# Moving a recurrent scan's first four slots one matmul group later, past the start of the query-key strip

## The chip, the cores and the metric

The kernel is one program on one core of a Trainium2 chip. The metric is the device time of a run in microseconds (us), and lower is better. Each engine of the core (TensorE, VectorE, ScalarE, GpSimd and SyncE) works through its own list of instructions in the order in which the program wrote them, and the engines meet through semaphores: an instruction may wait until a counter has reached a value, and whatever stands behind it on the same engine waits too.

## What is computed

The reference is one transformer block: a gated linear recurrence (the mixer), cross-attention to a memory, a gated feed-forward layer and the norms around them. The change touches the mixer. Cut to what matters (the gates and the stabilising maximum `m` are left short):

```python
proj = xn @ w_in                                  # 1024 tokens x 1024 features
qk, v, o, g = split(proj)                         # 4 heads; q, k 128 wide, v, o 256 wide
qk = silu(causal_dwconv(qk, conv_w))              # four taps along the tokens
def step((C, n, m), (q, k, v, i, f)):             # one chunk of one head
    w_intra, w_inter, decay, wa, m_t = weights(i, f, m)
    s   = (q @ k.T) * w_intra
    num = s @ v + w_inter * (q @ C)
    den = sum(s) + w_inter * (q @ n)
    h   = num / max(abs(den), exp(-m_t))
    C, n = decay * C + (wa * k).T @ v, decay * n + sum(wa * k)
h = head_rmsnorm(h, norm_g) * sigmoid(o)
x = x + h @ w_out
```

## The kernel before

**Strips and groups.** The big products run in strips of 256 weight columns. A strip is loaded by DMA, ScalarE rounds it into a high part `WH` (L944), VectorE subtracts that from the raw weights to get the low part `WL` (L1778), and TensorE multiplies with three matmuls for each pair of tiles: high by high, low by high, high by low (L2100, L2101, L2102). A strip falls into groups, `r` = 0, 1, 2, ...; a group of the strips used here is 24 matmuls of 512 columns or 48 of 256, ends in one PSUM bank, and has an evacuation. After the first head, each head `h` = 1, 2, 3 has the strips `("qk", h)`, `("v", h)`, `("o", h)` with four groups each, then `("wo", h - 1)` with sixteen.

**Slots.** The recurrence of head `h - 1` is computed between the groups of head `h`. It goes through 8 chunks of 128 tokens in 11 slots, p = 0 to 10. A table `PARTS`, keyed by strip and group, says which slots stand in front of which group, and every engine reads it in its own loop: before its share of a group it does its share of the slot. Slot p works on three chunks at once. It opens chunk p, it forms the output of chunk p - 1 and carries the state on, and it finishes chunk p - 3:

- TensorE: first, from slot 3 on, two transposes of `hs`, the scaled output of chunk p - 3 (L2225); then the transpose of k and the scores (L2242, L2243); then the products with v, with the state `Cst` and for the new state (L2258, L2260, L2262; chunk p - 1, so from slot 1 on).
- ScalarE: the weights `wT` and `wi` from exponentials (L977, L978), the scaled keys `ks` (L980), the squares of `hs` (L990) and, from slot 3 on, the high part `YH` of what is finished (L997).
- VectorE: mask and scores (`wT`, L1492 and L1496), the scaled queries `qs` (L1501), the state `Cst` (L1509 or L1512), the divisor (L1515 to L1517), the output `hs` (L1522), then, from slot 2 on, the norm's factor on the `hs` of chunk p - 2 (L1526) and, from slot 3 on, gain and gate (`yf`, L1537).
- GpSimd: the norm's factor itself (L833, L837), and the low part `YL` (L842).

**What a slot of TensorE waits for.** TensorE's slot p >= 3 begins with `pe.wait_ge(s_hn, e + 1)`: the transposes of chunk p - 3 need VectorE's L1526, which stands at the end of VectorE's share of slot p - 1. It also needs the `yf` (L1537) of slot p - 1's finished chunk, where there is one.

**What stands between the slots on VectorE.** Its loop over the groups does, for group `r` of strip n: the slot's share; in groups 1 and 2 one half of the low part of the next strip's weights (L1778); and then the group's evacuation. For a query-key group that is the convolution, read from the bank: a first tap (L1708), three more (L1711), in the groups 2 and 3 with three short ones for the halo (L1715), a copy of the new halo (L1721), and the finishing product of the group before (L1546). ScalarE makes a tanh of each convolution (L1104) ahead of its share of the next slot. For a value group the evacuation is ScalarE's (L1124); VectorE then only finishes the fourth query-key group, at value group 0.

```python
for n in range(NF):                                  # VectorE
    for r in range(ngroups(n)):
        run_parts(n, r, todo)                        # the slot's share
        ...
        if NGROUPS[kind] == 1 or r in (1, 2):        # half of WL of strip n + 1, L1778
        ...
        evac(n, r)
```

TensorE's loop is `run_parts(n, r, todo)` and then `group(n, r)`. The last head's slots stand in later strips, in lines that the change leaves alone.

Of the kernel before, what the change touches and what calls it, by code (L numbers as in the profile page):

```python
# [16 lines left out]
def build_block(nc, x, mem, norm_mix, norm_x, norm_ffn, norm_mem, norm_final, a_w_in, a_conv_w, a_gate_b,  # L17
# [44 lines left out]
    for n, r in GROUPS:  # L62
        kind = STRIPS[n][0]
# [29 lines left out]
    def part(kind, h, r, what):  # L93
        PARTS.setdefault((AT[kind, h], r), []).append(what)
# [4 lines left out]
    NP = TT + 3  # L99
    for h in range(1, H):  # L100
        for p in range(NP):
            kind, r = ("qk", p) if p < 4 else ("v", p - 3) if p < 7 else ("o", p - 7)
            part(kind, h, r, ("scan", h - 1, p))
    part("o", H - 1, 3, ("memnorm", 0, None))
    part("wo", H - 2, 3, ("memturn", 0, None))
# [2455 lines left out]
```

## Time and profile before

| what | value |
| --- | --- |
| time of the runs, median of 3 | 1367.91 us (1367.72 to 1368.07) |
| time of the profiled execution | 1367.47 us |
| its span, first to last instruction | 1365.6 us |
| TensorE, matmuls | busy 1353.0 us, 99% of the span |
| TensorE, weight loads | busy 1148.9 us, 84% |
| VectorE | busy 957.6 us, 70% |
| ScalarE | busy 512.7 us, 38% |
| GpSimd | busy 200.6 us, 15% |
| mean granted clock of TensorE | 0.998 |

Matmuls are pipelined: one of 512 columns is shown as 0.39 us long, while the next one starts 0.23 us after it. So the busy time of TensorE hides short standstills, and they have to be read from the distance between starts. The scan's slots in question lie, for the three heads, in the stretches from 86 to 145 us, 189 to 248 us and 292 to 351 us.

### The profile page before, as it was taken

The page shows a single profiled execution, that of the slowest core. Times are in us where ns is not written, and L with a number is a line of the kernel's source. Part 1 is how long each engine was busy: PE and PEld are TensorE (multiplying, and loading weights), DVE is VectorE, ACT ScalarE, POOL GpSimd, SP SyncE. Part 2 cuts the span into 40 slices and gives each one's busy share as a digit, 9 for nine tenths or more (in the row PEclk, how much of TensorE's full clock was granted, in tenths as well). Part 3 has the DMA queues.
Part 4 walks back from the last instruction along what each step waited for, and adds up shares of the span by engine and source line. Part 5 has one row for each costly group of instructions (what it writes and reads, how often), then busy time and mean ns, then how long its engine had stood idle before and what let it go on. Part 6 is the DMA issues. An engine that isn't in the chain of part 4 may idle for free.

```text
span 1365.6 us, 18090 instructions
## 1 busy us (share of the span) xinstructions
PE 1353.0 (99%) x6795; PEld 1148.9 (84%) x6795; DVE 957.6 (70%) x1666; ACT 512.7 (38%) x913; POOL 200.6 (15%) x224
## 2 busy tenths in 40 slices
PE   8999999999999999999999999999999999999998
PEld 8889889889889988888888888888888888888886
DVE  7767467467488875454687966777777777877876
ACT  7323313313335553122345523444344435322225
POOL 3002202202203000000023000000000004545441
PEclk9999999999999999999999999999999999999999
DMA  5211111111223211010033233144434447989803
GB/s 188 62 62 57 52 31 52 58 31 45 95 69 126 86 60 45 18 62 32 31 125 107 78 116 116 55 154 162 169 133 153 147 161 271 331 280 333 333 31 124
DMA packets 110040, 158.56 MB, mean 116 GB/s; under 512 B 6561, under 2 KB 68097, under 8 KB 109953
## 3 DMA queue, kind: packets, MB, share of 16 engines
q1 hardware_dynamic: 109952, 157.39, 33.4%
q8 instruction: 55, 0.90, 0.3%
q14 instruction: 33, 0.26, 0.1%
HBM read 114.89 MB, written 42.48 MB: 115 GB/s over the span
## 4 chain that ended last, share of the span: by engine, by line
PE 90%; DVE 5%; issue 1%; ACT 1%; DMA 0%; SPq 0%; POOL 0%; POOLq 0%; ACTq 0%; DVEq 0%
PE PS L2100 14%; PE PS L2102 14%; PE PS L2101 14%; PE PS L2453 9%; PE PS L2454 9%; PE PS L2452 9%; PE PS L2484 5%; PE PS L2486 5%; PE PS L2485 5%; DVE WL L1778 1%; DVE acc L1711 1%; PE PS L2258 1%; PE PS L2260 1%; PE PS L2262 1%; PE PS L2165 1%
## 5 line engine op out<-in xcount | busy, mean ns | idle before, releaser
L2100 PE MATMUL PS<-XH,WH 128*128 128x512 f32 (+1 forms) x480 | 186.0, 387 | 0.0
L2102 PE MATMUL PS<-XH,WL 128*128 128x512 f32 (+1 forms) x480 | 180.3, 376 | 0.0
L2101 PE MATMUL PS<-XL,WH 128*128 128x512 f32 (+1 forms) x480 | 180.2, 375 | 0.0
L1695 DVE TENSOR_TENSOR xT<-PS,xT 128x512 f32<-128x512 f32 x128 | 87.6, 688 | 44.2 <-PE PS L2102 43.9
L2102 PEld LDWEIGHTS PS<-XH,WL 128*128 128x128 f32 x480 | 90.3, 188 | 16.6
L2100 PEld LDWEIGHTS PS<-XH,WH 128*128 128x128 f32 x480 | 90.4, 188 | 16.0 <-issue 0.4
L2101 PEld LDWEIGHTS PS<-XL,WH 128*128 128x128 f32 x480 | 90.5, 188 | 15.5
L2100 PE MATMUL PS<-YH,WH 128*128 128x512 f32 x256 | 101.4, 396 | 0.0
L2102 PE MATMUL PS<-YH,WL 128*128 128x512 f32 x256 | 99.8, 390 | 0.0
L2101 PE MATMUL PS<-YL,WH 128*128 128x512 f32 x256 | 99.7, 389 | 0.0
L1919 DVE TENSOR_TENSOR xT<-PS,xT 128x512 f32<-128x512 f32 x104 | 70.4, 688 | 40.1 <-PE PS L2486 39.3
L902 POOL TENSOR_TENSOR W2A<-raw,W2A 128x512 fp32r<-128x512 f32 x20 | 29.1, 1456 | 385.0 <-ACT W2A L1293 385.0
L2100 PE MATMUL PS<-WH,XH 128*128 128x256 f32 x256 | 74.2, 290 | 0.2 <-issue 0.2
L2102 PE MATMUL PS<-WH,XL 128*128 128x256 f32 x256 | 72.4, 283 | 0.0
L2101 PE MATMUL PS<-WL,XH 128*128 128x256 f32 x256 | 72.4, 283 | 0.0
L1856 DVE TENSOR_TENSOR U<-PS,U 128x512 f32<-128x512 f32 x50 | 33.5, 689 | 53.7 <-PE PS L2454 53.7
L1778 DVE TENSOR_TENSOR WL<-raw,WH 128x1024 fp32r<-128x1024 f32 x54 | 65.8, 1227 | 2.2 <-ACT WH L944 2.2
L2452 PE MATMUL PS<-XH,WA 128*128 128x512 f32 x160 | 62.2, 389 | 0.0
L2454 PE MATMUL PS<-XH,WA 128*128 128x512 f32 x160 | 62.2, 389 | 0.0
L2452 PE MATMUL PS<-XH,WB 128*128 128x512 f32 x160 | 62.2, 389 | 0.0
L2454 PE MATMUL PS<-XH,WB 128*128 128x512 f32 x160 | 62.2, 389 | 0.0
L1856 DVE TENSOR_TENSOR SG<-PS,SG 128x512 f32<-128x512 f32 x50 | 33.5, 687 | 34.3 <-PE PS L2454 32.6
(413 smaller groups left out, 3492.1 us busy)
## 6 DMA issues: line engine op xcount, KB each, us to landing
forms_hi<-HS SPq DMA_DIRECT2D x56, 256.0 KB, 2.3
raw<-in_f_w_up_dram SPq DMA_DIRECT2D x11, 1024.0 KB, 5.9
rawE<-in_f_w_gate_dram SPq DMA_DIRECT2D x10, 1024.0 KB, 5.8
raw<-in_f_w_down_dram SPq DMA_DIRECT2D x40, 256.0 KB, 3.9
forms_lo<-U SPq DMA_DIRECT2D x32, 256.0 KB, 2.3
XH<-forms_hi SPq DMA_DIRECT2D x16, 512.0 KB, 7.3
raw<-in_a_w_in_dram SPq DMA_DIRECT2D x7, 1024.0 KB, 5.1
XL<-forms_lo SPq DMA_DIRECT2D x12, 512.0 KB, 8.2
```

Source lines behind the costliest of these rows:

```text
L1695: v.tensor_tensor(xt, PS[:, g % NB, :], xt, ALU.add).then_inc(s_fd, 1)
L1778: last = v.tensor_tensor(WL[:, (n + 1) % 2, at], raw_of(n + 1)[:, at], WH[:, (n + 1) % 2, at].bitcast(F32), ALU.subtract)
L1919: v.tensor_tensor(x, bank_of(g, which), x, ALU.add).then_inc(s_ee, 1)
L2100: mm(dst, wh, xh, start=(k == 0), stop=False)
L2101: mm(dst, wh, xl, start=False, stop=False)
L2102: last = mm(dst, wl, xh, start=False, stop=(k == len(tiles) - 1))
L2452: mm(bank, w[:, i, 0, at], xh[:, kk, :], start=start, stop=False, skip_group_check=True)
L2453: mm(bank, w[:, i, 0, at], xl[:, kk, :], start=False, stop=False, skip_group_check=True)
L2454: last = mm(bank, w[:, i, 1, at], xh[:, kk, :], start=False, stop=stop, skip_group_check=True)
L2484: mm(bank, w[:, i, 0, at], xh[:, u, :], start=start, stop=False, skip_group_check=True)
L2485: mm(bank, w[:, i, 0, at], xl[:, u, :], start=False, stop=False, skip_group_check=True)
L2486: last = mm(bank, w[:, i, 1, at], xh[:, u, :], start=False, stop=stop, skip_group_check=True)
```

## The change

Only the place of the slots changes. Before, slots 0 to 3 stand in front of query-key groups 0 to 3, value group 0 has none, and slots 4 to 6 stand in front of value groups 1 to 3. After, query-key group 0 has none, slots 0 to 2 stand in front of query-key groups 1 to 3, and slots 3 to 6 in front of value groups 0 to 3. Slots 7 to 10 stay in front of the four groups of strip o. It holds for three of the four heads' scans (the loop over h = 1, 2, 3).

```diff
     NP = TT + 3
     for h in range(1, H):
         for p in range(NP):
-            kind, r = ("qk", p) if p < 4 else ("v", p - 3) if p < 7 else ("o", p - 7)
+            kind, r = ("qk", p + 1) if p < 3 else ("v", p - 3) if p < 7 else ("o", p - 7)
             part(kind, h, r, ("scan", h - 1, p))
```

## Rows read from the trace of the kernel before

**Rows 1.** The page: busy us of TensorE's matmuls, share of the span

```profile
PE 1353.0 (99%) x6795; PEld 1148.9 (84%) x6795; DVE 957.6 (70%) x1666; ACT 512.7 (38%) x913; POOL 200.6 (15%) x224
```

**Rows 2.** Waits of TensorE from 86 to 360 us: total, times, longest

```profile
PE PS L2225 <- DVE hs L1526: 0.8, 3, 0.3
```

**Rows 3.** Chain of waits, 194.9 to 210 us: start, us, what

```profile
195.40 0.76 DVE acc L1708
...
208.99 0.36 DVE hs L1526
```

**Rows 4.** Timeline of TensorE, second head: start, us, line, tiles, [idle before]

```profile
189.38 0.27 PE L2242 MATMUL PS<-ident,QK 128*128 128x128 f32 x1
...
189.95 0.39 PE L2101 MATMUL PS<-XL,WH 128*128 128x512 f32 x1
...
195.20 0.27 PE L2242 MATMUL PS<-ident,QK 128*128 128x128 f32 x1
...
201.87 0.27 PE L2242 MATMUL PS<-ident,QK 128*128 128x128 f32 x1
...
208.50 0.39 PE L2101 MATMUL PS<-XL,WH 128*128 128x512 f32 x1
208.73 0.39 PE L2102 MATMUL PS<-XH,WL 128*128 128x512 f32 x1
209.39 0.44 PE L2225 MATMUL PS<-ident,hs 128*128 128x128 f32 x2 [0.27 <-DVE hs L1526]
...
222.53 0.38 PE L2225 MATMUL PS<-ident,hs 128*128 128x128 f32 x2
...
230.12 0.38 PE L2225 MATMUL PS<-ident,hs 128*128 128x128 f32 x2
```

**Rows 5.** Timeline of VectorE, the same head

```profile
195.40 0.75 DVE L1708 TENSOR_SCALAR acc<-PS,vcols 128x512 f32<-128x512 f32 x1 [4.40 <-PE PS L2102]
...
199.49 0.29 DVE L1492 TENSOR_TENSOR wT<-wT,causal 128x128 f32<-128x128 f32 x1 [0.80 <-ACT wT L977]
...
200.22 0.42 DVE L1509 COPY Cst<-PS 128x257 f32<-128x257 f32 x1
...
201.60 1.22 DVE L1778 TENSOR_TENSOR WL<-raw,WH 128x1024 fp32r<-128x1024 f32 x1
202.73 0.74 DVE L1708 TENSOR_SCALAR acc<-PS,vcols 128x512 f32<-128x512 f32 x1
...
206.81 0.29 DVE L1492 TENSOR_TENSOR wT<-wT,causal 128x128 f32<-128x128 f32 x1 [0.20 <-ACT wT L977]
...
210.38 0.74 DVE L1708 TENSOR_SCALAR acc<-PS,vcols 128x512 f32<-128x512 f32 x1
...
215.24 0.29 DVE L1492 TENSOR_TENSOR wT<-wT,causal 128x128 f32<-128x128 f32 x1 [0.20 <-ACT wT L977]
...
217.40 0.34 DVE L1526 TENSOR_SCALAR hs<-hs,small 128x256 f32<-128x256 f32 x1
217.66 0.60 DVE L1537 SCALAR_TENSOR_TENSOR yf<-PS,vcols,SG 128x128 f32<-128x128 f32 x2
218.18 0.74 DVE L1708 TENSOR_SCALAR acc<-PS,vcols 128x512 f32<-128x512 f32 x1
...
225.31 0.29 DVE L1492 TENSOR_TENSOR wT<-wT,causal 128x128 f32<-128x128 f32 x1 [1.88 <-ACT wT L977]
```

**Rows 6.** Timeline of ScalarE, the same head

```profile
214.28 0.63 ACT L1104 ACTIVATE QK<-acc 128x512 f32<-128x512 f32 x1 [4.67 <-DVE acc L1715]
...
222.07 0.64 ACT L1104 ACTIVATE QK<-acc 128x512 f32<-128x512 f32 x1 [3.35 <-DVE acc L1715]
```

**Rows 7.** Stretches: length, busy us of PE PEld DVE ACT POOL, granted clock, DMA

```profile
202.00:209.40 7.40, 7.13 (x35) 5.67 (x33) 6.92 (x17) 1.99 (x7) 1.09 (x2) 1.00 0.00 0
209.00:210.00 1.00, 0.73 (x7) 0.62 (x7) 1.00 (x3) 0.51 (x2) 0.30 (x1) 1.00 0.00 0
...
1360.00:1363.00 3.00, 0.00 (x0) 0.00 (x0) 1.71 (x2) 1.25 (x3) 0.93 (x2) 0.66 0.41 169
```

## The prediction

> **What bounds the kernel now.** I read the page first. TensorE's matmuls are busy for 99% of the span, VectorE for 70% [rows 1]. A busy TensorE is no proof of its peak, so the next question is where it stands still near the moved slots. The list of its waits from 86 to 360 us, which holds all three moved scans, has a single line: three waits, of 0.3 us at most, in which the transposes at the head of a slot (L2225) wait for VectorE's L1526 [rows 2]. They are the same wait, once for each head. The second head shows it: group 2's last matmul starts at 208.73, the next could start 0.23 later (the distance of its two last starts, 208.50 and 208.73), at 208.96; the transposes of slot 3 start at 209.39 [rows 4]. So the standstill is 0.43 us, of which only 0.27 appears as idle.
>
> The chain of waits tells what was late. It leaves TensorE at 195.40, with the first convolution instruction of query-key group 0, and comes back through L1526, which starts at 208.99 and lasts 0.36, for the transposes at 209.39 [rows 3, 4]. In between it is VectorE's program order: evacuation, slot, split of weights, evacuation, slot. VectorE's 70% is an average; from 202.0 to 209.4 it is busy for 6.92 of 7.40 us [rows 7]. Here it is the slower engine, and the first four slots are where that shows.
>
> **The change, part by part.** No instruction is added or removed, and no DMA is issued by a slot. What moves is the order, so I follow both engines from the start of slot 0, which now comes behind group 0, to slot 3.
>
> *TensorE.* Slot 0 to slot 1, with a group between: 195.20 - 189.38 = 5.82. Slot 1 to slot 2: 201.87 - 195.20 = 6.67. Slot 2 to the moment when slot 3 could start: 208.96 - 201.87 = 7.09 [rows 4]. After the change the same slots stand in front of the same kind of group (1, 2 and 3 for 0, 1 and 2), so the sum stays 19.58 us.
>
> *VectorE*, over the same time, in rounds of evacuation, slot and split:
> - It starts 0.20 behind the slot: 195.40 against 195.20 [rows 4, 5].
> - Round 1: from the evacuation of group 0 to the slot's first instruction 4.09 (195.40 to 199.49; the finishing, ScalarE's tanh and its exponential are inside), slot 0's three instructions 0.73 (199.49 to 200.22), the first split 1.13 (201.60 to 202.73). Sum 5.95.
> - Round 2: evacuation of group 1, 4.08 (202.73 to 206.81), slot 1's share 2.11 (199.49 to 201.60), the second split 1.13. Sum 7.32.
> - Round 3: evacuation of group 2, which has the halo's extra instructions, 4.86 (210.38 to 215.24), slot 2's share up to the end of L1526, 2.16 + 0.34 (215.24 to 217.40), and 0.04 until TensorE takes it (208.99 + 0.36 to 209.39). Sum 7.40 [rows 3, 4, 5].
>
> Together 0.20 + 5.95 + 7.32 + 7.40 = 20.87 us. The transposes of slot 3 are then 20.87 - 19.58 = 1.29 us late. Before, two rounds lay between: one with slot 1 and a split, and the short evacuation of group 1 with slot 2. The halo's evacuation of group 2 was behind slot 3. Now it is in front of it; and value group 0, which had no slot and let VectorE catch up after group 3, has one.
>
> *What is queued behind.* On TensorE all of slot 3 and value group 0 stand behind those transposes. What is late next is slot 4, which needs L1537 of VectorE's share of slot 3. From the end of L1526, VectorE's next instruction starts 0.08 earlier than that end (217.40 + 0.34 against 217.66). From the start of the evacuation of group 3 to its tanh 3.89 (218.18 to 222.07), from the tanh to the slot's first instruction 0.96 (214.28 to 215.24), from there to the end of both L1537 3.02 (215.24 to 217.66 + 0.60) [rows 5, 6]. With the two releases of 0.04 cancelling, that is 7.79 from slot 3 to slot 4, and TensorE needs 7.59 for a slot and a value group (230.12 - 222.53) [rows 4]. So slot 4 is 0.20 late. Slot 5 is not: before, the share of slot 4 began at 225.31 and ended 3.02 later, at 228.33, with slot 5 at 230.12 [rows 4, 5], 1.8 us to spare, of which a slot that now has ScalarE's `YH` of slot 3 in front takes a part.
>
> *The waits inside the slots 1 and 2.* Slot 2's products need `hs` of slot 1, which is the instruction in front of the second split; that starts 0.20 + 5.95 + 4.08 + 2.11 = 12.34 after slot 0, and slot 2 starts at 5.82 + 6.67 = 12.49. I take 0, and at most 0.2 as the other end. GpSimd's factor for L1526 is asked for at 20.5, some 8 us after `hs`, and its work is 1.09 us in a whole round [rows 7]; I take 0. The weight splits come no later than before up to the query-key strip's end, so the loads that SyncE's queue holds back for them don't either.
>
> *The sum for a head.* A group without a slot in front takes 5.82 less slot 0's own part, which is (189.95 - 189.38) - 0.23 = 0.34, so 5.48. From 189.38: 5.48 + 19.58 + 1.29 + 7.59 + 0.20 + 7.59 = 41.73, and slot 5 starts at 231.11 where it started at 230.12. That is 0.99 us later. From there on slots and groups are paired as before, TensorE has no other wait, and what follows is shifted as a whole. Three heads give 2.97 us. Against the profiled execution's own 1367.47 us that is 1370.4; the median of the runs is 0.44 higher, and the forecast for it is 1370.9 us.
>
> *The bounds of the late terms.* At the low end the two new waits come out as half of what the chains give, 0.75 for 1.49: a head then costs 0.25, all three 0.7. At the high end slot 2 loses 0.2 and slot 4, instead of 0.20, as much as round 3 (0.31 over its 7.09): 0.3 more for a head, 3.9 in all.
>
> *A rule on the clock.* In the microsecond that holds the present standstill (209 to 210) the granted clock is 1.00; from 1360 to 1363, where no matmul runs any more, it is 0.66 on average [rows 7]. A standstill of 1.29 us lies between what these rows show. The Trainium skill, "TensorE: Matmul & The Clock Gate", section "Why this matters for your kernels", says that TensorE falls back to the low one of its two clocks when it idles long enough between bursts. By the rule, if 1.29 us were long enough, the stretch up to slot 4 would run at half rate; that is a rival below, and the trace shows no standstill in the scan that would decide it.
>
> **The rivals.**
> - *The forecast:* VectorE's chain reaches slot 3 late by some 1.3 us. For it: the rounds are read off rows in which VectorE is already what TensorE waits for.
> - *Not slower: the splits fall out of the chain.* The two splits are 2.26 us of the 20.87 and have nothing to do with the slot. If VectorE got them done while it waits for a group or for ScalarE, its chain would be bound by TensorE's own groups. The point that decides is 0.86 us: with that much less, slot 3 waits no longer than the present 0.43, and the time stays at 1367.9; with 1.3 less it gains the three waits of 0.43 back, 1366.6. Against it: in program order the split stands between slot and evacuation, and in the trace it starts right behind the slot (201.60) with the evacuation right behind it (202.73), late for its group [rows 5]. The Trainium skill speaks for it: "Perfetto Trace Analysis", section "Identifying the Most-Contended Engine", measures VectorE's load by its occupancy, and 70% over the span would leave room for a delay. By the rule the change costs nothing, 1367.9; the stage's 6.92 of 7.40 us is against it.
> - *The delay goes on.* Slots 5 and 6 wait too, because ScalarE's split of strip o (in front of its share of slot 4) is late. Each would add some 0.3 for a head as above, 1372.7 for both. Against it are the 1.8 us to spare at slot 5.
> - *The clock falls* in the standstill of slot 3. At half rate the 7.59 us to slot 4 take twice as long: 3 x 7.59 = 22.8 more, 1393.7. Against it is the 1.00 in the present standstill.
>
> **How the numbers follow.** The forecast has 0.80, with a range of its own from 1369.7 to 1372.0; the splits out of the chain 0.10, the delay that goes on 0.07, the clock 0.03. A change of 0.2%, 2.74 us, is about what a measurement of this kernel can tell from none; the forecast of 2.97 lies just above it. Of the 0.80 I put 0.55 above the limit and 0.25 below. Slower by more: 0.55 + 0.07 + 0.03 = 0.65. Within: 0.25 and 0.07 of the splits, 0.32. Faster: the remaining 0.03. The range for 8 in 10 reaches from 1368.8 to 1372.7: below it lies the case of the splits, above it the clock and the rest of the delay.
>
> **What would show it.** Right: in each of the three scans the transposes of slot 3 (now between query-key group 3 and value group 0) wait for L1526 with some 1.3 us between when they could start and when they do, those of slot 4 wait 0.2 for L1537, and slot 5 lies 1.0 us further from the first matmul of query-key group 0. The chain of waits then holds three convolutions before slot 3, not two. Wrong: no wait at slot 3, or one at slots 1 and 2; a convolution that starts right at its group's end in groups 1 and 2; waits beyond slot 4; a granted clock under 1.00 in the scans.

## The result and the profile after

The changed kernel takes 1371.29 us in the median of 11 runs (1370.92 to 1372.06), the kernel before 1367.96 us beside it (1367.72 to 1369.18). The ratio is 1.0024, with a 95% interval from 1.0017 to 1.0032: slower by 3.33 us, where 2.97 us were forecast.

TensorE's list of waits, from 86 to 365 us, still has one line, the one of [rows 2], and still three waits. They are longer: 3.6 us shown as idle for 0.8 us.

```profile
PE PS L2225 <- DVE hs L1526: 3.6, 3, 1.2
```

The timeline of TensorE in the second head answers to [rows 4]. Query-key group 0 starts at 191.15, with no slot in front. Slot 0 (196.59), slot 1 (202.40) and slot 2 (209.07) now stand behind query-key groups 0, 1 and 2, slot 3 (217.51) behind group 3:

```profile
191.15 0.39 PE L2100 MATMUL PS<-XH,WH 128*128 128x512 f32 x1
...
196.59 0.27 PE L2242 MATMUL PS<-ident,QK 128*128 128x128 f32 x1
...
202.40 0.27 PE L2242 MATMUL PS<-ident,QK 128*128 128x128 f32 x1
...
209.07 0.27 PE L2242 MATMUL PS<-ident,QK 128*128 128x128 f32 x1
...
215.93 0.39 PE L2102 MATMUL PS<-XH,WL 128*128 128x512 f32 x1
217.51 0.44 PE L2225 MATMUL PS<-ident,hs 128*128 128x128 f32 x2 [1.19 <-DVE hs L1526]
...
225.05 0.28 PE L2102 MATMUL PS<-WH,XL 128*128 128x256 f32 x1
225.40 0.41 PE L2225 MATMUL PS<-ident,hs 128*128 128x128 f32 x2
...
233.03 0.38 PE L2225 MATMUL PS<-ident,hs 128*128 128x128 f32 x2
```

Group 3's last matmul starts at 215.93, the next could start 0.23 later, at 216.16; slot 3 starts at 217.51. The standstill is 1.35 us. Matmuls of 256 columns start 0.12 apart in this trace, so slot 4 could start 0.12 behind 225.05, at 225.17; it starts at 225.40, 0.23 late. The list of waits has no line for that one: the modelled end of the last matmul, 225.05 + 0.28, leaves only 0.07 us to be seen as idle. The distance of starts shows it. The other two heads have the same two standstills, 1.35 and 0.22 us in the first, 1.34 and 0.23 us in the third.

VectorE in the same stretch answers to [rows 5]:

```profile
196.79 0.75 DVE L1708 TENSOR_SCALAR acc<-PS,vcols 128x512 f32<-128x512 f32 x1 [4.75 <-PE PS L2102]
...
200.89 0.29 DVE L1492 TENSOR_TENSOR wT<-wT,causal 128x128 f32<-128x128 f32 x1 [0.80 <-ACT wT L977]
...
201.62 1.22 DVE L1778 TENSOR_TENSOR WL<-raw,WH 128x1024 fp32r<-128x1024 f32 x1
202.76 0.74 DVE L1708 TENSOR_SCALAR acc<-PS,vcols 128x512 f32<-128x512 f32 x1
...
208.96 1.22 DVE L1778 TENSOR_TENSOR WL<-raw,WH 128x1024 fp32r<-128x1024 f32 x1
210.09 0.74 DVE L1708 TENSOR_SCALAR acc<-PS,vcols 128x512 f32<-128x512 f32 x1
...
217.11 0.34 DVE L1526 TENSOR_SCALAR hs<-hs,small 128x256 f32<-128x256 f32 x1
217.37 0.75 DVE L1708 TENSOR_SCALAR acc<-PS,vcols 128x512 f32<-128x512 f32 x1
...
222.22 0.29 DVE L1492 TENSOR_TENSOR wT<-wT,causal 128x128 f32<-128x128 f32 x1 [0.20 <-ACT wT L977]
...
224.65 0.60 DVE L1537 SCALAR_TENSOR_TENSOR yf<-PS,vcols,SG 128x128 f32<-128x128 f32 x2
```

Only the first convolution waits for TensorE (4.75 us idle before it). From there VectorE hardly stops, and each later convolution starts behind the split of weights or the slot. The chain of waits, in the stretch from 196.7 to 218 us, runs through three convolutions and two splits, where [rows 3] had two and one:

```profile
196.79 0.76 DVE acc L1708
...
201.71 1.14 DVE WL L1778
202.84 0.67 DVE acc L1708
...
208.96 1.22 DVE WL L1778
210.17 0.67 DVE acc L1708
...
217.11 0.36 DVE hs L1526
```

How much a head loses is seen best from slot 5 of one head to slot 5 of the next. Before, the first and the last of the three:

```profile
127.15 0.38 PE L2225 MATMUL PS<-ident,hs 128*128 128x128 f32 x2
...
333.08 0.38 PE L2225 MATMUL PS<-ident,hs 128*128 128x128 f32 x2
```

After:

```profile
128.92 0.38 PE L2225 MATMUL PS<-ident,hs 128*128 128x128 f32 x2
...
337.14 0.38 PE L2225 MATMUL PS<-ident,hs 128*128 128x128 f32 x2
```

208.22 against 205.93 us for two heads is 1.14 us for one, and 3.4 us for three. The two waits give the same: 1.35 + 0.23 now, 0.43 before, 1.15 more. (The profiled execution of the changed kernel took 1372.06 us, the longest of its 11; so the distance between the two profiled executions, 4.59 us, is more than the change. Slot 5 of the first head is 1.77 us later, of which 0.63 arose before that head's first query-key group.)

### The profile page after: what moved, and what is told of

Same layout as the page of the kernel before. It is cut to its first block, busy times and chain, and to the rows that moved or that the text cites. A ratio compares the mean times of both kernels' runs of the same rounds, so it can differ in the third digit from the quotient of the medians.

```text
span 1370.2 us, 18090 instructions
## 1 busy us (share of the span) xinstructions
PE 1353.3 (99%) x6795; PEld 1148.2 (84%) x6795; DVE 956.5 (70%) x1666; ACT 512.2 (37%) x913; POOL 199.2 (15%) x224
## 4 chain that ended last, share of the span: by engine, by line
PE 88%; DVE 7%; issue 2%; ACT 2%; DMA 1%; POOL 0%; SPq 0%; POOLq 0%; DVEq 0%; ACTq 0%
PE PS L2100 13%; PE PS L2102 13%; PE PS L2101 13%; PE PS L2453 9%; PE PS L2454 9%; PE PS L2452 9%; PE PS L2484 5%; PE PS L2485 5%; PE PS L2486 4%; DVE acc L1711 1%; DVE WL L1778 1%; PE PS L2258 1%; PE PS L2260 1%; PE PS L2262 1%; PE PS L2165 1%
## 5 line engine op out<-in xcount | busy, mean ns | idle before, releaser
L944 ACT ACTIVATE WH<-raw 128x2048 fp32r<-128x2048 f32 x27 | 51.5, 1909 | 48.6 <-PE PS L2102 46.7
```

## The experiments

There were eight, each with five rounds beside the kernel before. *Theory A* is the forecast's: VectorE's program order reaches slot 3 late. *Theory B* is that slot 3's new place on TensorE costs the time. *Theory C* is that the splits are not in the chain.

**1. The splits out of the chain.** The changed kernel, with:

```diff
-                    if NGROUPS[kind] == 1 or r in (1, 2):
-                        for u in range(2) if NGROUPS[kind] == 1 else (r - 1,):
+                    if NGROUPS[kind] == 1 or r in ((0,) if kind == "qk" and h else (1, 2)):
+                        for u in range(2) if NGROUPS[kind] == 1 or not r else (r - 1,):
...
-                        if NGROUPS[kind] == 1 or r == 2:
+                        if NGROUPS[kind] == 1 or r in (0, 2):
```

The last pair of lines moves the signal that both halves are done.

> The changed kernel, with both halves of the value strip's low part made in query-key group 0 (VectorE is idle there) instead of groups 1 and 2, for the three moved scans. Theory A (VectorE's program order is late): the third convolution starts at its group's end, 0.78 us earlier, so slot 3's transposes wait 0.57 us instead of 1.35 and slot 4's still 0.23; 2.3 us less for three heads, 1369.0 us. Theory B (the cost lies in slot 3's new place on TensorE, among 256-column groups): no change, 1371.3 us. Theory C (the splits are not in the chain): 1371.3 us with the wait at 1.35.

Measured: 1368.79 us, ratio to the kernel before 1.0006 (0.9997 to 1.0015). By time the loss can't be told from none any more. In the timeline of TensorE the wait at slot 3 is down to 215.62 - 214.85 - 0.23 = 0.54 us:

```profile
214.85 0.39 PE L2102 MATMUL PS<-XH,WL 128*128 128x512 f32 x1
215.62 0.44 PE L2225 MATMUL PS<-ident,hs 128*128 128x128 f32 x2 [0.38 <-DVE hs L1526]
```

The slots stand where the change put them, so B falls; the splits are moved and the time follows, so C falls. The trace still has a rest: 0.54 us at slot 3 and 0.23 at slot 4, for 0.43 before, which makes 1.0 us for three heads. It is the third round by itself: the third convolution now starts 0.20 behind slot 2 (208.19 for 207.99), and 0.20 + 7.42 is 0.53 more than TensorE's 7.09.

**2. Slot 3 in the same place, a round less in front of it.** The kernel before, with:

```diff
-            kind, r = ("qk", p) if p < 4 else ("v", p - 3) if p < 7 else ("o", p - 7)
+            kind, r = ("qk", p) if p < 3 else ("v", p - 3) if p < 7 else ("o", p - 7)
```

> The kernel before with slots 0 to 2 in front of query-key groups 0 to 2, no slot at group 3, and slots 3 to 6 in front of value groups 0 to 3: slot 3 stands where the change puts it, but VectorE has a round less in front of it. Theory A: no wait at slot 3 (L1526 is done some 5 us ahead); the two halo convolutions then make L1537 late for slot 4 by 0.9 us. Per head 0.9 less the present 0.43 less 0.1 for pairing, 1.1 us in all: 1369.0 us. Theory B: as the changed kernel, 1371.3 us.

Measured: 1370.11 us, ratio 1.0015 (1.0006 to 1.0024). The waits show what A said: none at slot 3, and one on L1537 in its place, at slot 4. Its size was off, 224.00 - 222.69 - 0.12 = 1.19 us for the expected 0.9:

```profile
222.69 0.28 PE L2102 MATMUL PS<-WH,XL 128*128 128x256 f32 x1
224.00 0.41 PE L2225 MATMUL PS<-ident,hs 128*128 128x128 f32 x2 [1.03 <-DVE yf L1537]
```

VectorE makes the two halo convolutions back to back there, 4.77 us (211.19 to 215.96) and, up to slot 3's first instruction, 4.86 (215.96 to 220.82), and TensorE takes L1537 0.15 us behind its end (223.25 + 0.60 to 224.00). Which of these the expectation had smaller can't be said, since it gives only their sum. The time fits the waits: 3 x (1.19 - 0.43) = 2.3 us, 2.1 measured. So two groups have now been tried as the one without a slot in place of value group 0: query-key group 0 in the change, group 3 here. Both times the convolutions in front of a later slot came late.

**3. Without the halo.** The changed kernel, with:

```diff
-                        if half:
+                        if half and not h:
                             link(ins)
```

> The changed kernel without the three short halo instructions of query-key groups 2 and 3 in heads 1 to 3 (it leaves out the convolution's taps across the middle of the sequence). Theory A: the third round is 0.78 us shorter, the wait at slot 3 0.57 us, and the fourth round too, so that slot 4 waits no more: 1.0 us less per head, 1368.3 us. Theory B: 1371.3 us.

Measured: 1368.40 us, ratio 1.0002 (0.9993 to 1.0010). The wait at slot 3 was 214.72 - 213.91 - 0.23 = 0.58 us, and none was left at slot 4:

```profile
213.91 0.39 PE L2102 MATMUL PS<-XH,WL 128*128 128x512 f32 x1
214.72 0.44 PE L2225 MATMUL PS<-ident,hs 128*128 128x128 f32 x2 [0.42 <-DVE hs L1526]
```

So the 0.8 us that the halo adds to a convolution passes one for one into the wait (1.35 to 0.58), and the time follows: 2.9 us less than the changed kernel, for the 3 x (0.77 + 0.23) = 3.0 of the waits.

**4. The splits one group later, in the order before.** The kernel before, with:

```diff
-                    if NGROUPS[kind] == 1 or r in (1, 2):
+                    if NGROUPS[kind] == 1 or r in ((2, 3) if kind == "qk" and h else (1, 2)):
```

and the half `u` and the signal shifted with it.

> The kernel before with the two halves of the value strip's low part one group later (query-key groups 2 and 3), so that neither stands between the first convolution and slot 3. Theory A: the present wait of 0.43 us at slot 3 goes, nothing new comes (slot 4 has 4.8 us to spare, slot 5 1.8): 1.3 us less, 1366.7 us. Theory B: 1368.0 us. Theory C: 1368.0 us with the wait at 0.43.

Measured: 1377.05 us, ratio 1.0068 (1.0054 to 1.0082). This missed by 10 us. The wait at slot 3 did go, as A said; there is no line for L1526 any more. But value group 0, behind the fourth query-key group, needs both halves, and the second one now stood on VectorE behind the halo convolution of group 2 and slot 3. The list of waits has three long ones, with no releaser named:

```profile
PE PS L2100 <- issue: 7.1, 3, 2.4
```

In the timeline of the second head TensorE stands from 219.66 to 222.43, while VectorE's split runs at 221.11:

```profile
219.66 0.39 PE L2102 MATMUL PS<-XH,WL 128*128 128x512 f32 x1
222.43 0.36 PE L2100 MATMUL PS<-WH,XH 128*128 128x256 f32 x1 [2.38 <-issue]
```

```profile
221.11 1.22 DVE L1778 TENSOR_TENSOR WL<-raw,WH 128x1024 fp32r<-128x1024 f32 x1
```

My expectation had asked only which slot would be late, and not when the split's own consumer came. The standstills of 2.54 us explain 7.6 us, less 1.3 for the waits that went; the rest is the clock, in the last section.

**5. One head alone.** The kernel before, with `p + (h == 3)` for `p` and `4 - (h == 3)` for 4 in the line of the change.

> The change for the last of the three heads' scans alone (h = 3), the other two as before. Theory A: a third of the loss, 1.1 us, 1369.1 us, with waits of 1.35 and 0.23 us in that scan and 0.43 in the other two. Rival (a single event of the first scan, such as the landing of the stabilizers, makes the loss): 1368.0 us.

Measured: 1368.69 us against 1367.89, ratio 1.0006 (0.9997 to 1.0016). A loss of 1.1 us is about what can't be told from none by time, so the trace decides: three waits at slot 3 with 1.7 us shown as idle, of which the longest, 1.2, is that of the changed kernel and the others are 0.3 as before.

```profile
PE PS L2225 <- DVE hs L1526: 1.7, 3, 1.2
```

The loss comes in the one head that has the change, so it is no event of the first.

**6. A suspected cost doubled, nothing moved.** The kernel before; in query-key group 1 VectorE makes the first half of the low part once more, ahead of the real one:

```diff
-                            dve.wait_ge(s_whi, n + 2)
-                            at = slice(u * KT * P, (u + 1) * KT * P)
+                            dve.wait_ge(s_whi, n + 2); twice = kind == "qk" and h > 0 and r == 1; half = lambda t: t[:, 0:KT * P]
+                            at = slice(u * KT * P, (u + 1) * KT * P); twice and link(v.tensor_tensor(half(WL[:, (n + 1) % 2]), half(raw_of(n + 1)), half(WH[:, (n + 1) % 2]).bitcast(F32), ALU.subtract))
```

> The kernel before, with the first half of the value strip's low part made twice in query-key group 1 (a suspected cost doubled, nothing moved). Theory A: VectorE reaches L1526 1.2 us later, the wait at slot 3 grows from 0.43 to 1.6 us, three heads lose 3.5 us: 1371.5 us, the changed kernel's time with the slots where they were. Theory B (place on TensorE): 1368.0 us.

Measured: 1371.69 us, ratio 1.0030 (1.0019 to 1.0040). The wait at slot 3 is 211.79 - 209.88 - 0.23 = 1.68 us:

```profile
209.88 0.39 PE L2102 MATMUL PS<-XH,WL 128*128 128x512 f32 x1
211.79 0.44 PE L2225 MATMUL PS<-ident,hs 128*128 128x128 f32 x2 [1.53 <-DVE hs L1526]
```

With every slot in its old place, 1.2 us more of VectorE's work in the chain makes the wait 1.25 us longer and the kernel 3.80 us slower, a little more than the change does.

**7. The splits one group later, in the order after.** The changed kernel, with the edit of experiment 4.

> The changed kernel, with the two halves of the value strip's low part one group later (query-key groups 2 and 3). Theory A: the first split gives back only 0.1 us at slot 3, since the second convolution then starts at its group's end, and the second split now stands in front of the fourth convolution, so that L1537 is 1.1 us later for slot 4: waits of 1.2 and 1.3 us, 2.9 us more for three heads, 1374.2 us. A rival that counts the splits by the sum of VectorE's work alone: no change, 1371.3 us.

Measured: 1374.35 us, ratio 1.0049 (1.0036 to 1.0061). In the second head slot 3 stands still for 217.97 - 216.54 - 0.23 = 1.20 us, on L1526, and slot 4 for 227.00 - 225.52 - 0.12 = 1.36 us, on L1537, as expected. The list shows the idle part of them:

```profile
PE PS L2225 <- DVE yf L1537: 3.6, 3, 1.2
PE PS L2225 <- DVE hs L1526: 3.1, 3, 1.0
```

VectorE's instructions are the same as in the changed kernel, and only their order differs. So it is not the sum of that work that costs, but what stands in front of which slot.

**8. Both splits in group 2, in the order before.** The kernel before, with:

```diff
-                    if NGROUPS[kind] == 1 or r in (1, 2):
-                        for u in range(2) if NGROUPS[kind] == 1 else (r - 1,):
+                    if NGROUPS[kind] == 1 or r in ((2,) if kind == "qk" and h else (1, 2)):
+                        for u in range(2) if NGROUPS[kind] == 1 or kind == "qk" and h else (r - 1,):
```

> The kernel before with both halves of the value strip's low part in query-key group 2, behind slot 2's share and ahead of the third convolution. Theory A: the second convolution then starts at its group's end (0.66 us earlier than now), L1526 is done 0.2 us before slot 3 could start, and the present wait of 0.43 us goes in each head; value group 0, which needs both halves, finds them done some 5 us ahead; slot 5 keeps about 0.9 us. So 1.3 us less than the kernel before, 1366.7 us, with no wait on VectorE in the three scans. Rival (that wait is not in the way of the end): 1368.0 us. A wait at value group 0 as in the kernel with the halves in groups 2 and 3 would show as a standstill there.

Measured: 1366.22 us against 1367.80, ratio 0.9988 (0.9979 to 0.9997): faster than both kernels by a little, 1.6 us less than before (1.3 were expected) and some 5 less than after. TensorE has no wait on VectorE left in the three scans. Slot 3 starts 0.23 behind the matmul in front of it, the distance of an unbroken stream:

```profile
208.38 0.39 PE L2102 MATMUL PS<-XH,WL 128*128 128x512 f32 x1
208.61 0.38 PE L2225 MATMUL PS<-ident,hs 128*128 128x128 f32 x2
```

and L1526 (207.98 to 208.32) now stands in front of the two splits:

```profile
207.98 0.34 DVE L1526 TENSOR_SCALAR hs<-hs,small 128x256 f32<-128x256 f32 x1
208.24 2.35 DVE L1778 TENSOR_TENSOR WL<-raw,WH 128x1024 fp32r<-128x1024 f32 x2
```

## Why the prediction was right

- *What bounds the kernel there.* Right. The present wait on L1526 was the one that grew, in all three heads, and in the scans only slot 4 began to wait beside it, as forecast.
- *TensorE's 19.58 us from slot 0 to slot 3.* Measured 216.16 - 196.59 = 19.57.
- *VectorE's three rounds, 5.95, 7.32 and 7.40 us.* Measured 202.76 - 196.79 = 5.97, 210.09 - 202.76 = 7.33, 217.51 - 210.09 = 7.42. The standstill came out at 1.35 for 1.29.
- *Slot 4, 0.20 us late.* It is 0.23 late. The path from slot 3 to slot 4 is 7.89 for 7.79: both L1537 end at 225.25 and TensorE starts at 225.40, a release of 0.15 where I had put 0.04. It is 0.15 for L1537 in experiments 2 and 7 too (226.25 + 0.60 to 227.00 in the latter); why it is longer than that of L1526, no run shows. And slot 3 with its group took 7.66 for 7.59; 0.05 of that is in the two transposes, behind which the next matmul starts 0.27 after the first of them (217.51 to 217.78) and not 0.22.
- *The sum.* 1.14 us for a head where 0.99 were forecast. The measured terms close: 5.44 for the group without a slot (191.15 to 196.59), 19.57, 1.35, 7.66, 0.23 and 7.63 (225.40 to 233.03) make 41.88 us from the start of query-key group 0 to slot 5, for the forecast's 41.73 and the 40.74 of before. What was small by 0.15 is the standstill (0.06), the release of L1537 (0.10 on the path to slot 4) and the last slot and group (0.04), less 0.05 in the first two terms. Three heads lose 3.4 us, and the runs 3.33. The loss is over the 0.2% that the forecast named, though its interval reaches below it. The forecast's own range is not worked out right: its bounds of 0.7 and 3.9 us give 1368.6 to 1371.8, not 1369.7 to 1372.0. The measured 1371.29 lies in both.
- *Slots 1 and 2 without a wait, slot 5 on time.* Right: slot 1 follows slot 0 by 5.81 and slot 2 follows by 6.67, as in [rows 4], and slot 5 starts 0.12 behind its group's last matmul.
- *The rival with the splits out of the chain.* It did not happen: both splits stand in the chain, 1.14 (201.62 to 202.76) and 1.13 us (208.96 to 210.09), and in program order nothing takes them out unless they are written elsewhere. Experiment 1 did that, and the time fell to 1368.79, near the 1367.9 of that rival; the wait at slot 4, which it had not counted, stayed. The Trainium skill, "Perfetto Trace Analysis", section "Identifying the Most-Contended Engine", takes occupancy as VectorE's measure. The rival read 70% as room by it, and the trace does not bear that out: in this stage VectorE decided when slot 3 starts, as its 6.92 of 7.40 us there had said [rows 7].
- *The rival of the clock.* It did not happen in the changed kernel: in the microsecond of the standstill the granted clock is 1.00, and so it is on average from slot 0 to slot 5 of the second head. In the other two heads slot 3 to slot 4 take 7.88 and 7.89 us, as in the second (7.89).

```profile
217.00:218.00 1.00, 0.49 (x4) 0.49 (x5) 1.00 (x3) 0.51 (x2) 0.18 (x1) 1.00 0.00 0
196.00:233.00 37.00, 35.74 (x213) 31.48 (x212) 30.46 (x75) 11.89 (x31) 5.30 (x10) 1.00 0.10 30
```

## What to carry to other kernels

An engine at 70% of the span can be the bound of a stage. Where two engines go through the same groups in program order, add up each one's rounds from the point at which the second last waited for the first; the difference of the two sums is the coming standstill, to within 0.1 us in the prediction and 0.3 in experiment 2. A place in the order that looks empty (a group without a slot) may be where the slower engine catches up, so before it is filled, ask what stands in front of the next consumer, and for every piece of work that is moved ask when its own consumer comes (the expectation of experiment 4 did not). And a piece of work that is not urgent belongs behind the instruction that another engine waits for, not in front of it (experiment 8).

## What the runs showed of the hardware

The clock of TensorE fell in experiment 4, where I had not expected it. Its three scans have the same standstill of 2.5 us in front of value group 0. The stretches are: length, busy us of PE PEld DVE ACT POOL, granted clock, DMA.

```profile
113.20:115.80 2.60, 0.24 (x2) 0.01 (x1) 2.56 (x7) 0.93 (x3) 1.28 (x2) 1.00 0.00 0
115.80:121.40 5.60, 5.58 (x34) 5.60 (x35) 4.85 (x10) 1.17 (x2) 1.01 (x2) 0.70 0.62 187
219.80:222.40 2.60, 0.25 (x2) 0.01 (x1) 2.56 (x7) 0.93 (x3) 1.28 (x2) 1.00 0.00 0
222.40:228.20 5.80, 5.78 (x48) 5.80 (x49) 4.86 (x10) 1.22 (x2) 1.02 (x2) 1.00 0.61 184
...
328.00:333.90 5.90, 5.90 (x39) 5.90 (x39) 4.39 (x10) 2.01 (x2) 0.55 (x1) 0.73 0.57 178
```

In the first and the third head the granted clock is below full right behind the standstill (0.70 and 0.73 on average: part of the stretch at the lower of the two levels, 1.2 GHz, and part at 2.4), in the second head it stays at 1.00 behind an equal one. The value group shows the price: from its first matmul to slot 4 it takes 123.12 - 115.82 = 7.30 us in the first head and 228.25 - 222.43 = 5.82 us in the second; in the third it takes 7.31 (327.56 to 334.87).

```profile
115.82 0.36 PE L2100 MATMUL PS<-WH,XH 128*128 128x256 f32 x1 [2.38 <-issue]
...
123.12 0.38 PE L2225 MATMUL PS<-ident,hs 128*128 128x128 f32 x2
...
228.25 0.38 PE L2225 MATMUL PS<-ident,hs 128*128 128x128 f32 x2
```

So a fall cost 1.5 us, and with two of them the sum for experiment 4 is 7.6 + 3.0 - 1.3 = 9.3 us, where 9.0 were measured. Why the clock stayed at its full level behind the second of three equal standstills, no run shows. The Trainium skill, "TensorE: Matmul & The Clock Gate", section "Why this matters for your kernels", says that a long enough idle gap between bursts of matmuls brings the low clock back. The trace agrees for two of the three standstills of 2.5 us; at the changed kernel's 1.35 us it shows no fall.
